# Block 1's SSD mixer: the squares of two tiles added on GpSimd, two products with ones for a group in place of four

## The edit

After two squares GpSimd adds them in place (`y_sum`), and TensorE multiplies the sum with ones (`y_sq`): two products for a group. The first, formerly two products behind the third and fourth pair of heads, stands behind the fourth pair; the second stands after the second `pour` of the next group. The third square waits for the first product, and the counts of `yvar_done` follow.

```diff
...
-        dt_rows, dts_ready = sem("dt_rows"), sem("dts_ready")
+        dt_rows, dts_ready, ysum_ready = sem("dt_rows"), sem("dts_ready"), sem("ysum_ready")
...
                                             ALU.subtract).then_inc(blo_ready, 1)
                     b_at.add()
 
+            def y_sum(g, h):
+                pool.wait_ge(ysq_ready, g * 4 + 2 * h + 2)
+                nc.gpsimd.tensor_tensor(xdtd[:, 0], xdtd[:, 0], xdtd[:, 1], ALU.add).then_inc(ysum_ready, 1)
+
             def decayed_c(g, r):
                 pool.wait_ge(eh_ready, g * 8 + (r + 1))
                 nc.gpsimd.tensor_tensor(eh[r % 3][:, P:T], eh[r % 3][:, P:T], ct2[g % 2][:, P:T],
...
             for g in range(GROUPS):
                 if g:
                     gated(g - 1, 3)
+                    y_sum(g - 1, 1)
                     ssd_lo(g - 1)
-                    pool.wait_ge(yvar_done, g * 4)
+                    pool.wait_ge(yvar_done, g * 2)
                 for i in range(2):
                     ssd_cuts("a", g, i)
                 pool.wait_ge(da_ready, 2)
...
                         decayed_c(g, r + 1)
                     if r % 2 == 0 and r:
                         gated(g, r // 2 - 1)
+                    if r == HPG - 1:
+                        y_sum(g, 0)
                     ssd_cuts("b", g, r)
             gated(GROUPS - 1, 3)
+            y_sum(GROUPS - 1, 1)
             ssd_cuts("end", 0)
             ssd_lo(GROUPS - 1)
             for i in (1, 2):
...
                 act.wait_ge(y_ready, g * 4 + (j + 1))
                 act.wait_ge(st_done, g * 3 + 3)
                 if j >= 2:
-                    act.wait_ge(yvar_done, g * 4 + (j - 1))
+                    act.wait_ge(yvar_done, g * 2 + 1)
                 nc.scalar.activation(xdtd[:, j % 2], xs2[g % 2][:, j], ACT.Square).then_inc(ysq_ready, 1)
 
             def y_rstd(g):
 
-                act.wait_ge(yvar_done, g * 4 + 4)
+                act.wait_ge(yvar_done, g * 2 + 2)
                 own.did(nc.scalar.activation(eh[0], bank[2], ACT.Ln, scale=1.0 / 512, bias=lneps[:, 0:1]))
                 own.wait()
                 nc.scalar.activation(eh[1], eh[0], ACT.Exp, scale=-0.5).then_inc(yrstd_ready, 1)
...
             nc.tensor.matmul(bank[5][:, 0:P], ones, small[:, 128:256], start=True, stop=True).then_inc(cs_mm, 1)
             pour("in", 3)
 
-            def y_sq(g, j):
-                pe.wait_ge(ysq_ready, g * 4 + (j + 1))
-                if j == 0:
+            def y_sq(g, h):
+                pe.wait_ge(ysum_ready, g * 2 + (h + 1))
+                if h == 0:
                     pe.wait_ge(yrstd_ready, g)
-                nc.tensor.matmul(bank[2], ones, xdtd[:, j % 2], start=(j == 0), stop=(j == 3)).then_inc(yvar_done, 1)
+                nc.tensor.matmul(bank[2], ones, xdtd[:, 0], start=(h == 0), stop=(h == 1)).then_inc(yvar_done, 1)
 
             def group(g):
                 xs, ct = xs2[g % 2], ct2[g % 2]
                 pour("a", g, 0)
-                if g:
-                    y_sq(g - 1, 2)
                 pour("a", g, 1)
                 if g:
-                    y_sq(g - 1, 3)
+                    y_sq(g - 1, 1)
                 pour("a", g, 2)
                 if g:
                     pe.wait_ge(dm_ready, g * 8)
...
                                                      eh[r % 3][:, cols], start=False, stop=True) for r in heads]
                     last[0].then_inc(y_mm, 1)
                     last[1].then_inc(y_mm, 1)
-                    if j >= 2:
-                        y_sq(g, j - 2)
+                    if j == 3:
+                        y_sq(g, 0)
 
             for g in range(GROUPS):
                 group(g)
                 b_at.add(4)
             pour("end", 0)
-            y_sq(GROUPS - 1, 2)
-            y_sq(GROUPS - 1, 3)
+            y_sq(GROUPS - 1, 1)
             pour("end", 1)
             pour("end", 2)
             last4[:] = [(fd, fd.n - 3 + i) for i in range(4)]
```

## The computation

```python
def rms_norm(x, w):
    xf = x.astype(jnp.float32)
    return xf * lax.rsqrt(jnp.mean(xf * xf, axis=-1, keepdims=True) + RMS_EPS) * w.astype(jnp.float32)

def ssd_mixer(u, w_in, conv_w, conv_b, dt_bias, a_log, d_skip, norm_w, w_out):
    zxbcdt = u @ w_in
    ...
    y = y_diag + y_off + d_skip.astype(jnp.float32).reshape(g_, r_)[:, :, None] * xs
    y = y.reshape(bsz, seq, SSD_D_INNER) * jax.nn.silu(z.astype(jnp.float32))
    y = rms_norm(y.reshape(bsz, seq, g_, SSD_D_INNER // g_), norm_w.reshape(g_, SSD_D_INNER // g_))
    y = y.reshape(bsz, seq, SSD_D_INNER).astype(u.dtype)
    return y @ w_out
```

## Where the time went without the edit

| | |
|---|---|
| time, median of 3 runs | 2394.31 us (2393.36 to 2395.41) |
| profiled execution: time, span | 2390.82 us, 2389.0 us |
| TensorE matmul busy over the span | 2319.1 us (97%) |
| GpSimd, ScalarE, VectorE busy | 1197.9 us (50%), 892.2 us (37%), 891.5 us (37%) |
| the mixer's four groups | from about 100 to 400 us of the span |
| the 16 products with ones (line 2739), first and last start | 122.3 to 390.9 us |

### Its profile

The page is one execution under the profiler, slowest core; times in us unless marked ns, Lnnn a source line. Parts: engine busy times, 40 slices in busy tenths (PEclk is TensorE's granted clock), DMA queues, the critical chain, the costliest instruction groups (busy, mean ns, idle before and its releaser), DMA issues.

```text
span 2389.0 us, 31666 instructions
## 1 busy us (share of the span) xinstructions
PE 2319.1 (97%) x12399; PEld 1864.4 (78%) x12399; DVE 891.5 (37%) x1447; ACT 892.2 (37%) x1256; POOL 1197.9 (50%) x1052
## 2 busy tenths in 40 slices
PE   8999999899999999999999999998999999999998
PEld 6777777688888777777768888876888888989897
DVE  5546555421221423666432222244444233313132
ACT  4343332624324443555261432344232224323233
POOL 4555665444444466888644444443213334555452
PEclk9999999999999999999999999999999999999999
DMA  5222221232232222222223223213211212333321
GB/s 151 71 64 79 71 71 60 73 105 89 88 105 88 71 96 62 63 63 62 76 77 105 88 88 105 88 62 109 54 36 36 66 58 60 101 88 88 106 80 62
DMA packets 237434, 188.94 MB, mean 79 GB/s; under 512 B 9280, under 2 KB 228861, under 8 KB 237197
## 3 DMA queue, kind: packets, MB, share of 16 engines
q1 hardware_dynamic: 233616, 183.66, 24.9%
q10 hardware_dynamic: 3708, 3.79, 0.5%
HBM read 185.30 MB, written 2.10 MB: 78 GB/s over the span
## 4 chain that ended last, share of the span: by engine, by line
PE 86%; POOL 6%; ACT 5%; issue 2%; DVE 1%; ACTq 0%; DMA 0%; DVEq 0%; SPq 0%; POOLq 0%
PE ps L2494 43%; PE ps L2696 12%; PE ps L1365 8%; PE ps L635 4%; PE ps L2583 2%; PE ps L2517 2%; POOL w_lo L1770 2%; POOL hdd L420 1%; POOL hdd L418 1%; PE ps L2557 1%; PE ps L2527 1%; PE ps L1427 1%; PE ps L1332 1%; PE ps L1476 1%; PE ps L701 1%
## 5 line engine op out<-in xcount | busy, mean ns | idle before, releaser
L1770 POOL TENSOR_TENSOR w_lo<-raw,w_hi 128x512 fp32r<-128x512 f32 (+2 forms) x760 | 897.4, 1214 | 851.4 <-ACT w_hi L1926 850.7
L1926 ACT ACTIVATE w_hi<-raw 128x2048 fp32r<-128x2048 f32 (+2 forms) x190 | 330.0, 1738 | 524.4 <-PE ps L2494 362.9
L2494 PE MATMUL ps<-a_hi,w_hi 128*128 128x512 f32 (+1 forms) x912 | 294.0, 354 | 8.5 <-POOL a_lo L841 4.5
L2494 PE MATMUL ps<-b_hi,w_hi 128*128 128x512 f32 x752 | 296.3, 394 | 3.2 <-POOL w_lo L1770 3.2
L2494 PE MATMUL ps<-b_hi,w_lo 128*128 128x512 f32 x752 | 298.0, 396 | 0.0
L2494 PE MATMUL ps<-b_lo,w_hi 128*128 128x512 f32 x752 | 296.2, 394 | 0.0
L2494 PE MATMUL ps<-a_lo,w_hi 128*128 128x512 f32 (+1 forms) x912 | 294.1, 354 | 0.0
L2494 PE MATMUL ps<-a_hi,w_lo 128*128 128x512 f32 (+1 forms) x912 | 293.5, 353 | 0.0
L2494 PEld LDWEIGHTS ps<-a_hi,w_hi 128*128 128x128 f32 x912 | 162.7, 190 | 36.7 <-issue 10.8
L2494 PEld LDWEIGHTS ps<-a_hi,w_lo 128*128 128x128 f32 x912 | 161.7, 191 | 24.4
L2494 PEld LDWEIGHTS ps<-a_lo,w_hi 128*128 128x128 f32 x912 | 160.9, 190 | 24.6
(11 more groups left out here) (371 smaller groups left out, 4212.1 us busy)
## 6 DMA issues: line engine op xcount, KB each, us to landing
raw<-in_mlp_w_dram SPq DMA_DIRECT2D x128, 512.0 KB, 4.3
raw<-in_w_up_dram SPq DMA_DIRECT2D x44, 512.0 KB, 4.9
raw<-in_ssd_w_in_dram SPq DMA_DIRECT2D x40, 512.0 KB, 4.8
raw<-in_hgrn_w_in_dram SPq DMA_DIRECT2D x48, 256.0 KB, 3.2
raw<-in_w_in_dram SPq DMA_DIRECT2D x24, 512.0 KB, 4.7
raw<-in_ssd_w_out_dram SPq DMA_DIRECT2D x16, 512.0 KB, 4.3
raw<-in_w_down_dram SPq DMA_DIRECT2D x16, 512.0 KB, 4.3
raw<-in_ple_w_gate_dram SPq DMA_DIRECT2D x12, 512.0 KB, 4.0
```

The costliest lines, as they stand in the source:

```text
L1770: last = nc.gpsimd.tensor_tensor(w_lo[:, slot, piece], raw[:, slot, i * q:(i + 1) * q], w_hi[:, slot, piece].bitcast(F32), ALU.subtract)
L1926: nc.scalar.activation(w_hi[:, slot, at:at + n], raw[:, slot, 0:n], ACT.Copy).then_inc(whi_ready, 1)
L2494: last = nc.tensor.matmul(ps[:, b + s, 0:nn], w[:, k, m * P:(m + 1) * P], v[:, k, c0 + s * nn:c0 + (s + 1) * nn], start=(k == 0 and first) ...
```

## Forecast, written ahead of the run

The prediction took TensorE to bound this stage. Losses of 10 us (waits in groups 0 to 2), 5 us (slow matmuls) and 1 us (group 3) sum to 16 us, giving 2410 us, range 2398 to 2416.

## Measured

Change in run time: +0.8%.

The change made the kernel slower: 2411.98 us median (2411.09 to 2413.64, 4 runs) against 2393.84 us of before on the same chips, a ratio of 1.008 (95% interval 1.0068 to 1.0092), 18.1 us more.

What follows compares the result with a forecast made beforehand.

Steps and rivals of the forecast that it cites:

- The long waits in groups 0 to 2: Groups 0, 1 and 2: the last product waits over 5 us, ends about 4.5 us later; 3.4 us lost each, 10 us.
- The wait in group 3: Group 3: first add stands behind subtractions ending at 384.11, so its product waits about 2.3 us, net 1 us lost.
- The slow matmuls behind a stop: TensorE after a stop: nine slowed matmuls cost about 1.8 us; three restarts cost 5 us.
- What the removed products give: TensorE: eight of sixteen products with ones go, about 1 us each; without the last one, at most about 7 us saved.
- The product behind the last group: Behind the last group: removing the last product saves nothing, since TensorE stands 3.59 us for VectorE there anyway.

## Looking back

### Why the prediction was right, and where its terms were off

The main cause of the slower kernel is order, not work. The third square may not overwrite the sum before the first product has read it; that product was moved behind the last heads' matmuls, and ScalarE's rounding of a weight chunk stands behind that square, GpSimd's four subtractions behind the rounding, the last gating behind the subtractions, and the last square, the add and the last product behind that. TensorE, busy without a gap there before, waited 18.1 us in four stops. With only the orders on ScalarE and GpSimd changed, and all eight adds kept, the kernel took 2384.08 us against 2393.01 before, while the change as made took 2411.98. The Trainium skill's "PSUM — Partial Sum Buffer" (Engine vs sequencer instructions) says that the queues of ScalarE, VectorE and GpSimd are strict first in, first out; the 11.40 us that ScalarE stood ahead of the third square, with the rounding next in its program, agree.

- **The long waits in groups 0 to 2.** Forecast: over 5 us each, from a rounding about 3.3 us late and an add of about 1.3 us. Measured: 5.30 us in group 1, the add 1.27 us. Put ahead of the third square, the rounding took the wait down to 2.09 us and the time to 2397.38 us; the third square's wait alone, in the kernel before with four products and no add, cost 10.3 us (2403.34 us). With the gating ahead of the subtractions and the rounding still late, these three waits were gone and the time was 2388.41 us.
- **The wait in group 3.** Forecast: about 2.3 us, behind 5.46 us of subtractions. Measured: 2.16 us.
- **The slow matmuls behind a stop.** Forecast: 1.8 us for each of three. This term was too small, and it left out the fourth stop. With a granted clock of 0.50 to 0.61 on average just behind the stops, the chain shows 6.63, 7.41, 6.27 and 6.79 us for the 24 matmuls there, in place of 5.61: 4.7 us more. The products themselves took 2.08 us three times and 1.50 once, where a product ahead of these matmuls had taken about 1.0: 3.7 us more. Together 8.4 us and not 5.
- **What the removed products give.** Forecast: at most about 7 us for seven of the eight. With the orders changed and all waits for the add gone, these seven are 7.2 us on TensorE's chain, so this term held.
- **The product behind the last group.** Forecast: it saves nothing, since TensorE stands for VectorE there anyway. This step failed: 1.1 us came off. From the start of the last rounding to TensorE's restart it took 10.78 us before (389.92 to 400.70) and 9.66 us after (410.59 to 420.25), as VectorE's four scalings took 5.82 us in place of 6.94; the first took 0.75 in place of 1.88 us. VectorE waits there for the norm's factor, whose logarithm ScalarE computes behind that rounding. The product itself is not on this path: in both traces the logarithm starts as the rounding ends, and the product had ended before. All four kernels with one product there took 9.65 or 9.66 us, both with two took 10.78; whether the number of products decides it, and how, stays open.

The terms as measured, 18.1 us of waits and 8.4 us of slow matmuls less 7.2 us of products and 1.1 us behind the last group, make 18.2 us; the measured loss is 18.1 us, and the forecast was 16. The mechanism and the waits were read rightly. That the sum came so near is in part luck: the slow matmuls were put 3.4 us too low, and the 1.1 us left out went the other way. The wait's size came from one reading: the last square had been only just in time before, so every microsecond added ahead of it went to TensorE.

### What to carry to other kernels

When an operation saves work on the busiest engine by letting another buffer's reader run later, follow what stands behind the new wait in each engine's program; here a weight chunk for another matrix carried the delay into the norm. A wait that ends "just in time" in the trace has no slack to give. Before the saved work is given up, try the order: the same adds, put ahead of the weight work, turned 18 us lost into 9 us gained.

### What the runs showed of the hardware that was not expected

Stops of the same length left TensorE's clock at different levels. In the kernel before, with its first two products both moved behind the last heads' matmuls, TensorE stopped for 2.28 us in each of groups 0, 1 and 2. Behind the stop of group 0 the granted clock was 1.00 and the 24 matmuls took 5.61 us; behind that of group 1 it was 0.61 on average and they took 6.41:

```profile
144.00:148.40 4.40, 4.34 (x17) 3.23 (x18) 1.79 (x3) 3.12 (x5) 0.00 (x0) 1.00 0.63 219
```

```profile
234.60:239.00 4.40, 4.39 (x10) 2.85 (x11) 1.04 (x2) 2.38 (x3) 0.00 (x0) 0.61 0.61 213
```

In the changed kernel with ScalarE's rounding put ahead of the third square, the 2.09 us stop of group 1 left the clock at 1.00 as well:

```profile
233.30:236.00 2.70, 2.67 (x10) 1.87 (x11) 0.12 (x1) 1.45 (x3) 0.00 (x0) 1.00 0.49 173
```

The price of such a stop beyond its own length is thus uncertain by some 1.6 us: 0.8 us for the 24 matmuls and 0.8 for the product ahead of them (1.92 and 1.12 us).

VectorE's four scalings behind the last group took 6.94 us with four products for a group and 5.82 with two, against 2.74 us for the same four in group 1; in the last place GpSimd's subtractions run beside them, in group 1 nothing does. The Trainium skill's "GPSIMD Engine Reference" (Specifications) has the two engines share an interface to SBUF, with contention where a VectorE instruction has two SBUF inputs, as these have. The longer times agree. The 1.1 us between the two kernels lie in the first scaling alone: before, it took 1.88 us and GpSimd's subtraction, which started within 0.06 us of it, 1.29; after, 0.75 and 1.85. The other three took 1.75 to 1.78 us in both. What decides which of the two goes first was not tried.
